# Queries from raw fp32 weights, meta tokens as one 64-column block, sixteen weight slots

**Profiler page.** One profiled execution on the slowest core, in us unless ns is written; L12 is line 12 of the kernel. 1 busy time (PEld: TensorE's weight loads), 2 busy tenths in 40 slices (PEclk: granted clock), 3 DMA queues, 4 the chain that ended last, 5 costly groups with the idle time before them and its releaser, 6 DMA issues.

```text
span 343.3 us, 4348 instructions; the slowest of 8 cores (331.2 to 343.3 us)
## 1 busy us (share of the span) xinstructions
PE 323.6 (94%) x1653; PEld 260.8 (76%) x1653; DVE 255.8 (75%) x340; ACT 212.9 (62%) x285; POOL 27.5 (8%) x44
## 2 busy tenths in 40 slices
PE   4797999999999999999999999999999999999990
PEld 4564657888878788878888885787888888888880
DVE  2698958798985858674626798989976966966864
ACT  1465595777653488657518969628685785775710
POOL 1010007900010001000000020010000000000001
PEclk9999899999999999999999999999888888888886
DMA  7998740447227100034999999997999999999701
GB/s 191 317 336 263 217 179 4 138 177 206 88 100 196 52 1 2 0 124 103 319 294 344 327 292 319 308 303 225 305 319 327 317 326 323 306 327 311 247 0 61
DMA packets 22996, 73.75 MB, mean 215 GB/s; under 512 B 4032, under 2 KB 4288, under 8 KB 22848
## 3 DMA queue, kind: packets, MB, share of 16 engines
q1 hardware_dynamic: 22976, 73.48, 67.8%
HBM read 72.39 MB, written 1.05 MB: 214 GB/s over the span
## 4 chain that ended last, share of the span: by engine, by line
PE 75%; DVE 9%; DMA 6%; ACT 3%; SPq 2%; issue 2%; POOL 1%; POOLq 0%; DVEq 0%; ACTq 0%
PE ps L458 71%; DMA w_raw<-in_weights 6%; DVE w_lo L1131 2%; PE ps L557 2%; PE ps L551 2%; SPq L380 2%; ACT w_hi L854 1%; ACT X L981 1%; DVE xb L1145 1%; POOL rstd L1570 0%; DVE rtmp L1297 0%; DVE xb L1146 0%; DVE stats L1137 0%; DVE res L1500 0%; POOL rstd L1571 0%
## 5 line engine op out<-in xcount | busy, mean ns | idle before, releaser
L1131 DVE TENSOR_TENSOR w_lo<-w_raw,w_hi 128x1024 fp32r<-128x1024 f32 x114 | 133.5, 1225 | 10.9 <-ACT w_hi L854 10.9
L854 ACT ACTIVATE w_hi<-w_raw 128x1024 fp32r<-128x1024 f32 x114 | 112.3, 1050 | 10.9 <-DMA w_raw<-in_weights 10.9
L458 PE MATMUL ps<-w_hi,hT_hi 128*128 128x512 f32 (+2 forms) x280 | 89.2, 403 | 2.9 <-ACT w_hi L854 2.7
L458 PE MATMUL ps<-w_lo,hT_hi 128*128 128x512 f32 (+2 forms) x280 | 86.9, 395 | 2.1 <-DVE w_lo L1131 2.0
L458 PE MATMUL ps<-w_hi,hT_lo 128*128 128x512 f32 (+2 forms) x280 | 86.5, 393 | 0.0
L458 PEld LDWEIGHTS ps<-w_lo,hT_hi 128*128 128x128 f32 (+1 forms) x280 | 51.4, 188 | 16.5 <-DVE w_lo L1131 4.5
L458 PEld LDWEIGHTS ps<-w_hi,hT_hi 128*128 128x128 f32 (+1 forms) x280 | 50.2, 189 | 15.9 <-issue 4.7
L458 PEld LDWEIGHTS ps<-w_hi,hT_lo 128*128 128x128 f32 (+1 forms) x280 | 52.0, 189 | 12.6
L854 ACT ACTIVATE hT_hi<-ps 128x1024 fp32r<-128x1024 f32 (+2 forms) x13 | 10.8, 828 | 26.5 <-PE ps L543 11.1
L458 PE MATMUL ps<-w_hi,uT_hi 128*128 128x512 f32 (+1 forms) x68 | 23.3, 428 | 0.0
L458 PE MATMUL ps<-w_lo,uT_hi 128*128 128x512 f32 (+1 forms) x68 | 22.6, 418 | 0.0
(11 more groups left out here) (212 smaller groups left out, 377.5 us busy)
## 6 DMA issues: line engine op xcount, KB each, us to landing
w_raw<-in_weights SPq DMA_DIRECT2D x118, 512.0 KB, 6.3
xb<-in_x_prior SPq DMA_DIRECT2D x7, 512.0 KB, 7.1
gates<-in_b_gate SPq DMA_DIRECT2D x1, 1024.0 KB, 5.2
rows<-in_ln_g SPq DMA_DIRECT2D x2, 512.0 KB, 7.6
rows<-in_ln_b SPq DMA_DIRECT2D x2, 512.0 KB, 9.5
rows<-in_t_rows SPq DMA_DIRECT2D x1, 576.0 KB, 6.4
xb<-in_x_own SPq DMA_DIRECT2D x2, 256.0 KB, 3.5
rows<-in_t_rows SPq DMA_DIRECT2D x1, 512.0 KB, 9.7
```

Source lines behind the costliest of these rows:

```text
L458: return nc.tensor.matmul(o, lhsT, rhs, start=start, stop=stop, skip_group_check=True)
L854: return fn(dst, src, ACT.Copy)
L1131: V.tensor_tensor(w_lo[:, s, :], w_raw[:, s, :], w_hi[:, s, :].bitcast(F32), ALU.subtract).then_inc(dve_wlo, 1)
```

**Starting point.**

- median of 3 runs: 346.09 us (344.78 to 346.81)
- the profiled execution: 345.42 us, span of its slowest core 343.3 us
- spans of the 8 cores: 331.2 to 343.3 us
- granted TensorE clock: 0.99 on cores 2 and 3, 0.934 to 0.942 on the others
- busy share: TensorE, VectorE, ScalarE, GpSimd: 94%, 75%, 62%, 8%
- read from HBM by the slowest core: 72.39 MB

**Reference program.**

```python
h = layer_norm(concat([meta_tokens, x]))          # 16 + 1024 tokens, 1024 wide, fp32
a_q, a_f, a_i, a_g, b_q, b_k, b_v, g_a, g_b = split(h @ w_in)
A = hgrn2(silu(a_q), lb + (1 - lb) * sigmoid(a_f), a_i, a_g)   # gated linear recurrence, chunks of 64
B = window_attention(rope(b_q), rope(b_k), b_v, sink)          # 128 back, and the meta tokens
m = sigmoid(g_a + b) * (A @ w_proj_a) + sigmoid(g_b + b) * (B @ w_proj_b)
h = layer_norm(ALPHA * h + m @ w_o)
h = layer_norm(ALPHA * h + square(relu(h @ w_up)) @ w_down)    # w_up 1024 x 4096
```

**Modification.** The queries' product takes its weights as they landed, in fp32, and the tokens as an fp32 copy (`hT_raw`, made by ScalarE), so that its four granules are not split. The high and low parts of the 32 first columns of the `ext` tile go side by side into `stack`, 64 columns; the forget gates and inputs of the meta tokens then take 16 matmuls (that block by the weights' high and by their low part) where they took 24, and one matmul by `sel` adds the two parts of the forget gates. The recurrence's first step works on 64 rows. Sigmoids of own gates stand behind the copy of the queries, and the splits of the first granules and the order of products up to `bq` are rearranged; `ext_kv` shares a bank with `own_kv`. From the first granule of `up1` on there are sixteen weight slots, four of them in space that earlier stages have left. In the last two normalizations VectorE adds the epsilon, and the output is stored in three pieces.

```diff
+MORE = 4
 N_A = BLOCKS.index(("w_in", 0, 2, C_GATE + 3 * HALF, HALF))
+N_MORE = UNITS[U["up1"]][1][0]
...
+    if g >= N_MORE:
+        period, at = divmod(g - N_MORE, SLOTS + MORE)
+        if at < MORE:
+            return SLOTS + at
+        turn = N_MORE - N_A + SLOTS * period + at - MORE
+    return [4, 5, 6, 7, 8, 9, 10, 11, 2, 3, 0, 1][turn % SLOTS]
...
-RAW = [g for name in ("pa0", "pa1") for g in UNITS[U[name]][1]]
+RAW = [g for name in ("q", "pa0", "pa1") for g in UNITS[U[name]][1]]
...
+            elif slot_of(g) == SLOTS:
+                unit_done(sp, f"i{PRIOR - 1}")
+            elif slot_of(g) == SLOTS + 1:
+                unit_done(sp, "pb1")
+            elif slot_of(g) == SLOTS + 2:
+                sp.wait_ge(dve_m, 2)
+            elif slot_of(g) == SLOTS + 3:
+                sp.wait_ge(pe_mT, 2)
+            sp.dma_start(raw_of(g), weights[g]).then_inc(w_landed[slot_of(g)], 16)
...
-        for c in range(2):
+        for c, cs in enumerate(OUT_PIECES):
             sp.wait_ge(dve_out, c + 1)
-            sp.dma_start(out[:, HALF * c:HALF * (c + 1)], y[:, HALF * c:HALF * (c + 1)]).then_inc(out_saved, 16)
-        sp.wait_ge(out_saved, 32)
+            sp.dma_start(out[:, cs], y[:, cs]).then_inc(out_saved, 16)
+        sp.wait_ge(out_saved, 16 * len(OUT_PIECES))
...
+        def meta_tokens(name):
+            pe.wait_ge(act_stack, 1)
+            pe.wait_ge(dve_stack, 1)
+            u = U[name]
+            bank_free(u)
+            ids = UNITS[u][1]
+            for at, g in enumerate(ids):
+                pe.wait_ge(*lo_sem(g))
+                s = slot_of(g)
+                for k in range(2):
+                    cs = slice(HALF * k, HALF * (k + 1))
+                    mm(ps[0:PAIR, bank(name), :], stack[:, 2 * at + k, :], w_hi[:, s, cs], at == k == 0, False)
+                    ins = mm(ps[0:PAIR, bank(name), :], stack[:, 2 * at + k, :], w_lo[:, s, cs], False,
+                             at == len(ids) - 1 and k == 1)
+            ins.then_inc(pe_unit, 1)
+        def raw_query():
+            pe.wait_ge(act_raw, 1)
+            bank_free(U["q"])
+            ids = UNITS[U["q"]][1]
+            for at, g in enumerate(ids):
+                landed(pe, g)
+                for k in range(2):
+                    ins = mm(ps[:, bank("q"), :], hT_raw[:, 2 * at + k, :], w_raw[:, slot_of(g), HALF * k:HALF * (k + 1)],
+                             at == k == 0, at == len(ids) - 1 and k == 1)
+                if at < len(ids) - 1:
+                    ins.then_inc(pe_w, 1)
+                if at == 1:
+                    transpose_tokens(1)
+            ins.then_inc(pe_unit, 1)
+        def meta_sum():
+            act_took(pe, "ext_f")
+            pe.wait_ge(pool_sel, 1)
+            mm(ps[0:PAIR, 4, :], sel[0:PAIR, :], parts[0:PAIR, :], True, True).then_inc(pe_sum, 1)
...
-                mm(ps[0:META, 4, :], tri[0:META, 0:META], sg[0:META, :], True, True).then_inc(pe_D, 1)
+                for half in range(2):
+                    rows = slice(32 * half, 32 * (half + 1))
+                    last = mm(ps[rows, 4, :], tri[rows, rows], parts[rows, :], True, True)
+                last.then_inc(pe_D, 1)
...
-        tokens("q", 0, after={1: lambda: transpose_tokens(1)})
-        tokens("ext_f", 1, META)
+        raw_query()
+        meta_tokens("ext_f")
         transpose_tokens(2)
         act_took(pe, "q")
         transpose4(7, lambda h: qpre[:, P * h:P * (h + 1)], pe_qT)
-        tokens("ext_i", 1, META)
+        meta_sum()
+        meta_tokens("ext_i")
         tokens("f0", 2)
+        tokens("own_kv", 0, n=256)
         decay_sums(0)
-        tokens("own_kv", 0, n=256)
         tokens("ext_kv", 1, n=256)
+        tokens("i0", 2)
         keys_values(0)
-        tokens("i0", 2)
...
+            if i == 1:
+                copy(stack[:, :, 0:32], ps[:, 2:4, :].rearrange("p b (k n) -> p (b k) n", n=P)[:, :, 0:32]
+                     ).then_inc(act_stack, 1)
...
+                act.wait_ge(pe_sum, 1)
+                fn(sg[0:PAIR, :], ps[0:PAIR, 4, :], ACT.Sigmoid).then_inc(act_meta, 1)
+                return
...
+                fn(parts[rows, :], fl[rows, :], ACT.Ln, scale=valid[rows, 10:11], bias=valid[rows, 11:12]).then_inc(act_ln, 1)
+                fn(kk[rows, :], fl[rows, :], ACT.Identity, scale=valid[rows, 12:13], bias=valid[rows, 10:11]
+                   ).then_inc(act_k, 1)
...
-        w_high(2)
+        w_high(3)
         own_high(1)
+        w_high(6)
+        act.wait_ge(dve_lo, 1)
+        copy(hT_raw[:, :, :].rearrange("p k n -> p (k n)"), ps[:, 2:4, :].rearrange("p b n -> p (b n)")
+             ).then_inc(act_raw, 1)
         w_high(8)
         taken("own_f", fpre[:, :])
-        w_high(10)
         taken("own_i", pv[:, :])
-        w_high(12)
         hT_high(1)
         taken("q", qpre[:, :])
-        w_high(14)
...
+        taken("ext_f", parts[0:PAIR, :], PAIR)
+        hT_high(2)
+        w_high(14)
         act.wait_ge(act_lb, 1)
         forget(0)
-        hT_high(2)
         act.wait_ge(pe_qT, 1)
         fn(qsig[:, :], ps[:, 7, :], ACT.Sigmoid).then_inc(act_qs, 1)
         log_tables()
-        w_high(16)
         act.wait_ge(dve_of, 1)
         own_f = fst[:, :, :].rearrange("p h n -> p (h n)")
         fn(pin[:, 2, :], own_f, ACT.Ln).then_inc(act_oln, 1)
         fn(pin[:, 1, :], own_f, ACT.Copy, scale=-1.0, bias=1.0).then_inc(act_own_k, 1)
+        values(0)
         logs(0)
         act.wait_ge(dve_scan, 1)
         fn(QE[:, :], pin[:, 2, :], ACT.Exp)
         fn(decay[:, :], heads4(pin[:, 2, :])[:, :, CHUNK - 1], ACT.Exp).then_inc(act_Eq, 1)
-        values(0)
-        decays(0)
...
-        w_high(52)
+        w_high(50)
...
+                V.tensor_tensor(stack[:, :, 32:64], ps[:, 2:4, :].rearrange("p b (k n) -> p (b k) n", n=P)[:, :, 0:32],
+                                stack[:, :, 0:32].bitcast(F32), ALU.subtract).then_inc(dve_stack, 1)
...
-        w_low(2)
+        w_low(3)
         own_low(1)
         w_low(6)
         stats_x(1)
-        w_low(9)
+        w_low(8)
         norm_x(1)
-        w_low(12)
         stats_x(2)
-        hT_low(1)
-        norm_x(2)
         dve.wait_ge(small_in, 32)
         dve.wait_ge(lbrow_in, 32)
         V.tensor_tensor(lbd[:, :], lbl[:, 0, :], lbl[:, 1, :], ALU.subtract)
         mark(V.tensor_scalar(negsink[:, :], sinks[:, :], -1.0, None, ALU.mult))
         V.tensor_tensor(sg[:, :], lbrow[:, :], omlrow[:, :], ALU.subtract).then_inc(dve_lbd, 1)
-        w_low(13)
-        hT_low(2)
-        w_low(14)
+        hT_low(1)
+        norm_x(2)
...
+        hT_low(2)
+        w_low(14)
...
+            V.tensor_scalar(rstd[:, n % 2:n % 2 + 1], mv[:, n % 2, 1:2], LN_EPS, None, ALU.add).then_inc(dve_var, 1)
...
+        for cs in OUT_PIECES:
+            scale(n2, y, cs).then_inc(dve_out, 1)
...
+            ins = G.tensor_tensor(sel[0:PAIR, cs], ident[0:PAIR, 0:32], ident[0:PAIR, 32:64], ALU.add)
+        ins.then_inc(pool_sel, 1)
...
-        inv_std(PRIOR + 2)
-        inv_std(PRIOR + 3)
+        for n in range(2):
+            i = PRIOR + 2 + n
+            pool.wait_ge(dve_var, n + 1)
+            r = rstd[:, i % 2:i % 2 + 1]
+            G.tensor_tensor(r, r, neghalf[:, 0:1], ALU.pow).then_inc(pool_rstd, 1)
...
+    is_meta = np.arange(P) % 32 < META
+    valid[:, 10] = is_meta
+    valid[:, 11] = ~is_meta
+    valid[:, 12] = -1.0 * is_meta
```

More of the change, by code:

```diff
@@ L22 @@
 CHUNK = 64
+PAIR = 64
 PRIOR = T // P - 1
@@ L33 @@
 PIECES = [slice(0, HALF // 2), slice(HALF // 2, HALF), slice(HALF, D)]
+OUT_PIECES = [slice(0, HALF), slice(HALF, 3 * HALF // 2), slice(3 * HALF // 2, D)]
 ALPHA = 2.0 ** 0.25
@@ L153, in sb @@
         return t
+    at_high = base[0]
     w_hi = sb("w_hi", [P, SLOTS, GRAN], F32R)
+    hT_raw = sb("hT_raw", [P, KT, P], at=at_high + 12 * GRAN)
     at_raw = base[0]
@@ L159, in build @@
     w_lo = sb("w_lo", [P, SLOTS, GRAN], F32R, at=at_raw)
+    at_hi = base[0]
     hT_hi = sb("hT_hi", [P, 3, KT, P], F32R)
@@ L179, in build @@
     fl = sb("fl", [P, HALF])
+    at_pair = base[0]
     log_hi = sb("log_hi", [P, HALF], F32R)
     log_lo = sb("log_lo", [P, HALF], F32R)
+    stack = sb("stack", [P, KT, PAIR], F32R, at=at_pair)
+    parts = sb("parts", [P, HALF], at=at_pair + 4 * HALF)
     kk = sb("kk", [P, HALF])
@@ L214, in build @@
     uT_lo = sb("uT_lo", [P, 2, 4, P], F32R, at=at_X + 24 * HALF)
+    more_raw = [sb(f"more_raw{n}", [P, GRAN], at=at) for n, at in enumerate(
+        (at_hi, at_x + 4 * D, at_prior + 24 * HALF, at_prior))]
+    more_lo = [sb(f"more_lo{n}", [P, GRAN], F32R, at=at) for n, at in enumerate(
+        (at_hi, at_x + 4 * D, at_prior + 24 * HALF, at_prior))]
+    more_hi = [sb(f"more_hi{n}", [P, GRAN], F32R, at=at) for n, at in enumerate(
+        (at_hi + 4 * D, at_pin, at_prior + 8 * HALF, at_prior + 16 * HALF))]
     masks = sb("masks", [P, LVW + CHUNK])
@@ L241, in build @@
     vmeta = sb("vmeta", [META, P])
+    sel = sb("sel", [P, PAIR])
     after_r = sb("after_r", [P, P], F32R)
```

(114 more changed lines are left out.)

16 lines of the change are left out of this document (7 added, 9 removed).

**Effect.** The edit saved 1.3% of the run time.

The changed kernel takes 340.55 us (median of five runs) where the kernel before takes 345.26 us in five beside them: ratio 0.9866, 95% interval 0.9839 to 0.9894. Disturbed runs are left out of the ratio. The profiled execution took 340.55 us. Its slowest core is core 4 now (338.5 us; core 0 before, 343.3 us). All eight cores run the feed-forward layer at the lower clock; before, cores 2 and 3 did not.

What follows compares the result with a forecast made beforehand. TensorE was taken to bound from 40 us to the end of the feed-forward layer. A net 4.2 us from the products and 0.8 us at the end sum to 5.0 us saved: 341.1 us, range 338.2 to 344.6.

Steps and rivals of the forecast that it cites:

- Meta tokens' products: Meta tokens' forget and input products: sixteen matmuls each in 3.7 us instead of 24 in 5.55, 3.7 us saved by both.
- Queries' product: Queries' product at the start: in fp32, 8.2 us with its transposes instead of 10.65, 2.4 us saved, no split waited for.
- Decay sums: Recurrence's decay sums: one more fp32 matmul, which with the one adding the two parts costs about 1.9 us.
- The end: End of the kernel: epsilon's addition leaves GpSimd and the last store is halved, an estimated 0.8 us saved.
- Slots: Sixteen weight slots: nothing gained of their own, as DMA is at 0.99 with TensorE never idle.
- The clock as the way to the other side: Low clock some 50 us earlier through denser work: 10 us more, kernel about 351 us; chance of slower 0.05.

**Why the prediction was right, and where a step of it missed.**

The prediction was 341.1 us and the time 340.55: 4.7 us less than before, 5.0 forecast. The main cause is the one that was forecast: TensorE is busy from 40 us to its last matmul, so that what left its queue at the start came off the end. On the slowest cores the first prior tile's product (`f0`) begins 3.4 us earlier (48.06 instead of 51.50 us), and TensorE's last matmul ends 3.8 us earlier (331.65 instead of 335.48). That the number came out so close is in part luck: the saving on the queries was put 1 us too high and the cost of the decay sums 0.9 us too high, and these two misses cancel.

- **Meta tokens' products: the size held, for 2.5 of the 4.7 us.** Twice 1.85 us less, 1.0 us for the added sum, was forecast: 2.7 us. From the first of them to `f0` it is 9.84 us instead of 12.35 on the slowest cores, 9.89 instead of 12.62 in the mean. With 24 matmuls in each put back, the kernel took 3.5 us more than the changed one on the same chip (333.38 against 329.91 us). That is more than the matmuls' own time: the 24 also wait for the low part of the whole tile, up to 3.06 us, where the 64-column block needs that of 32 columns.
- **Queries' product: the step that missed.** It was said to save 2.4 us, with no split waited for. That figure was read from a core with a wait of 1.99 us and slow matmuls behind it, where the product took 10.65 us; on six of the eight cores of the same profile it took 8.3 to 9.0. In fp32 its matmuls and the transposes among them take 7.9 us on the slowest core, but 1.29 us of waiting came behind, for a low part of the meta tokens' tile that VectorE makes only after the lower-bound rows have landed. Net it is 1.45 us on the slowest core, and 0.3 us in the mean of all eight (9.00 to 8.73 us). With that low part made ahead of those rows TensorE's wait was gone on every core. The way to `f0` took 17.9 us on the cores that kept a granted clock of 1.00, where it took 18.7 in the mean in the kernel with twelve slots beside it, though on two of these cores the next tile then came 0.3 and 0.5 us late. With the block taken out, the fp32 queries and the shorter end gave the kernel nothing over sixteen slots alone (333.38 against 333.25 us on one chip), though its cores' mean span was 1.0 us shorter (328.8 against 329.8 us).
- **Decay sums: the step that missed the other way.** A second matmul, the two on 32 rows each, was priced at 0.9 us. From `f0` to the first matmuls of the recurrence on the tokens themselves both kernels take 33.7 us; the two small matmuls begin 0.01 us apart and last 1.05 us together, where one lasted 1.03. The section on row and column tiling in the Trainium skill's "TensorE: Matmul & The Clock Gate" says that small matmuls on different row groups run at the same time, and the trace agrees.
- **The end: 0.8 us estimated.** Behind TensorE's last matmul it is 0.92 us on the slowest cores, but 0.3 us in the mean of those at the low clock (7.39 to 7.07 us). Another 0.34 us, on every core, comes from the first normalization, which has the same shorter way to its `rstd` (one over the standard deviation) and was left out.
- **Slots: right for these runs, wrong as a rule.** "The DMA is at 0.99 with TensorE never idle, so earlier transfers only wait longer" holds at the granted clock of 0.81: the feed-forward stretch is 92.66 us with twelve slots and with sixteen. At a granted clock of 1.00 the stretch was 81.8 us in the mean with twelve slots, and with sixteen alone 80.33 us on seven of eight cores, 80.6 in the mean. Sixteen slots alone made the kernel 4.1 and 3.7 us faster on two chips (0.988 and 0.990 of before). Put together with the rest, the change gave 0.977 on one of them. With twelve slots ScalarE there waits for landed weights, and the second normalization's rows, queued behind them, land late: the end behind the stretch was 8.5 us in the mean where it is 7.4 with sixteen. The prediction read the slots' worth from a core at the low clock alone, although two cores of the same profile ran at 0.99, took 81.3 and 82.0 us for the stretch, and had TensorE standing in it for 0.5 and 0.8 us. "HBM Reference" of the Trainium skill, under its specifications, gives a core about 358 GB/s while its neighbour streams too. At a granted clock of 1.00 one core moved 297 to 340 GB/s from 235 to 315 us with twelve slots and 319 to 338 with sixteen, which agrees with transfers that have little left to give.
- **The clock as the way to the other side did not come.** The low level began at 235.1 instead of 240.7 us, 5.6 us earlier where 50 was feared: 0.97 to 0.94 in 200 to 250 us, and 0.24 us lost. The price put on it, the ratio of the clocks, was also too high. The same stretch takes 92.66 us at 0.81 and 80.33 at 1.00, a factor of 1.15 and not 1.23, so that 50 us would have cost 6 to 7 us and not 10, by an estimate from these two.

What stays open: on a chip whose clock in the layer changed between 0.81 and 1.00, the changed kernel with twelve slots came to 0.994 of before, where 0.987 was expected. In the traced run TensorE never stood in the layer, and the layer's length followed from the time at either clock, so the missing slots cost nothing in it. Its slowest core had waited 2.42 us ahead of the meta tokens' product and then ran the layer at 0.85, in 90.0 us, where most cores had 0.87 or 0.88 and took about 88. Neither before nor the unchanged changed kernel was traced on that chip, so it is not shown how much of the ratio is that wait and how much the clock.

**What to carry to other kernels.**

A matmul taken out of a queue that is busy to the end is worth its full time, if what the next one needs is ready earlier too: look at the next operand's maker, and at the waits in front of it in its engine's order. Price a stage from all cores: the slowest one's wait may be its own, as the 10.65 us of the queries' product were where most cores took 8.3 to 9.0. How deep a prefetch must be is read at the highest clock that the chip grants; here a profile at the lower one showed nothing of it. Since the slowest core sets the time, a wait on one core counts in full: on a second chip the changed kernel's slowest core had waited 2.86 us behind the queries' product, and took 329.0 us where the mean was 325.4.

**What the hardware showed.**

- The feed-forward stretch, same work: 92.66 us at a granted clock of 0.81, 80.33 us at 1.00, a factor of 1.15. Pairs of its matmuls of 512 columns begin 0.53 us apart at 0.81 and 0.46 at 1.00. The ratio 0.81 is what the Trainium skill's "TensorE: Matmul & The Clock Gate", Part 1, gives for a peak-current limit, 13/16. That page says it takes a whole die; in the profile of before, cores 2 and 3 ran at 0.99 beside cores 0 and 1 at 0.934 and 0.938, and the measurement decides. On two of the three chips of the experiments the layer ran at 1.00 with all eight cores busy.
- After TensorE stood for 3.06 us its matmuls went in pairs of 0.83 us instead of 0.46, the lower of its two levels (1.2 GHz), for some 3 us; after 1.29 us of standing they did not.
- Four fp32 matmuls of 128x512 took 3.43 us, 0.86 each, where three fp32r passes of one take 0.69 (0.46 a pair): fp32 costs TensorE a quarter more, and saves the splits.
- Two fp32 matmuls of 512 columns, one on rows 0 to 31 and one on rows 32 to 63, took 1.05 us together; one on 16 rows took 1.03.
